# Constant products of TensorE between and behind the sums of squares of four LayerNorms

## What was changed

Behind each of the first seven sums of squares of a norm TensorE multiplies the 128x128 identity by 320 columns of the constants into bank 5, in float32, and nothing reads the result. Behind the eighth sum nine more such products stand, except in the last norm of the kernel. The products wait for no semaphore and signal none.

```diff
+            def keep_busy(n):
+
+                for _ in range(n):
+                    pe.matmul(PS[5][:, 0:T], C("ident"), con[:, 0:T], start=True, stop=True)
+
             def ln(l, w):
                 k, n0 = 8, ln_at(l, w)
...
                     pe.wait_ge(ln_sq, n0 + m + 1)
                     pe.matmul(PS[7][:, 0:T], ones(), sqx[:, m, :], start=(m == 0), stop=(m == k - 1))\
                         .then_inc(ln_sqs, 1)
+                    if m < k - 1:
+                        keep_busy(1)
+                if (l, w) != (DEPTH - 1, 2):
+                    keep_busy(9)
```

## The program it belongs to

```python
def layer_norm(x, g, b):
    xf = x.astype(jnp.float32)
    mu = jnp.mean(xf, -1, keepdims=True)
    var = jnp.mean(jnp.square(xf - mu), -1, keepdims=True)
    return ((xf - mu) * lax.rsqrt(var + LN_EPS) * g.astype(jnp.float32) + b.astype(jnp.float32)).astype(x.dtype)

for l in range(DEPTH):
    m, ... = token_mixers(x, ...)
    x = layer_norm(DEEPNORM_ALPHA * x + m, ln1_g[l], ln1_b[l])
    f = swiglu(...) if l % 2 == 0 else moe_swiglu(...)
    x = layer_norm(DEEPNORM_ALPHA * x + f, ln2_g[l], ln2_b[l])
```

## Where the time went without the edit

| | before |
|---|---|
| time, median of 3 runs | 1764.94 us (1764.79 to 1766.91) |
| profiled execution: its time, its span | 1761.52 us, 1759.7 us |
| TensorE products, busy | 1555.0 us (88%) |
| VectorE, busy | 1153.0 us (66%) |
| ScalarE, busy | 813.4 us (46%) |
| GpSimd, busy | 828.7 us (47%) |
| chain that ended last | TensorE 47%, VectorE 29%, GpSimd 10%, issue 9%, ScalarE 4% |
| granted TensorE clock, mean | 0.929 |

### Profiler output for the unedited kernel

The page is one execution under the profiler, slowest core; times in us unless marked ns, Lnnn a source line. Parts: engine busy times, 40 slices in busy tenths (PEclk is TensorE's granted clock), DMA queues, the critical chain, the costliest instruction groups (busy, mean ns, idle before and its releaser), DMA issues.

```text
span 1759.7 us, 22898 instructions
## 1 busy us (share of the span) xinstructions
PE 1555.0 (88%) x8707; PEld 1361.5 (77%) x8707; DVE 1153.0 (66%) x1564; ACT 813.4 (46%) x1352; POOL 828.7 (47%) x414
## 2 busy tenths in 40 slices
PE   7798888899799999688988898888999899899885
PEld 6687787787699999567888788765878778778774
DVE  6779786557611011686979844855787688688774
ACT  4544443532333243353534434322666566567653
POOL 4457565426376667343756642440343244234332
PEclk9999899989899999898998997996999999999987
DMA  5222223312355453322222332233687588588771
GB/s 230 96 96 75 70 72 101 144 48 90 121 165 160 130 159 106 123 72 96 77 85 81 95 127 72 72 133 114 217 324 291 199 308 304 200 301 306 262 253 41
DMA packets 57523, 264.66 MB, mean 150 GB/s; under 512 B 9024, under 2 KB 9664, under 8 KB 48448
## 3 DMA queue, kind: packets, MB, share of 16 engines
q1 hardware_dynamic: 57408, 263.11, 43.3%
HBM read 254.54 MB, written 8.54 MB: 150 GB/s over the span
## 4 chain that ended last, share of the span: by engine, by line
PE 47%; DVE 29%; POOL 10%; issue 9%; ACT 4%; DMA 1%; POOLq 0%; ACTq 0%; DVEq 0%; SPq 0%
POOL fl L528 7%; PE ps L1320 6%; PE ps L1321 6%; PE ps L1322 6%; DVE cacc L1565 6%; PE ps L1025 5%; PE ps L1026 4%; PE ps L1027 4%; PE ps L1293 3%; DVE ml L1907 2%; DVE kT L1473 2%; DVE qT L1473 2%; DVE pw L1538 1%; DVE G L1810 1%; POOL ml L592 1%
## 5 line engine op out<-in xcount | busy, mean ns | idle before, releaser
L548 POOL TENSOR_TENSOR Wl<-raw,Wh 128x1024 fp32r<-128x1024 f32 x138 | 344.5, 2500 | 351.3 <-ACT Wh L619 351.0
L1025 PE MATMUL ps<-Xh,Wl 128*128 128x320 f32 x976 | 335.0, 343 | 49.1 <-POOL Wl L548 31.4
L1907 DVE TENSOR_TENSOR ml<-mraw,mh 128x1408 fp32r<-128x1408 f32 (+1 forms) x160 | 299.4, 1892 | 105.1 <-ACT mh L910 104.5
L592 POOL TENSOR_TENSOR ml<-mraw,mh 128x1408 fp32r<-128x1408 f32 (+1 forms) x56 | 184.9, 3302 | 363.5 <-ACT mh L910 363.5
L910 ACT ACTIVATE mh<-mraw 128x1408 fp32r<-128x1408 f32 (+1 forms) x216 | 268.4, 1252 | 112.5 <-PE ps L1322 109.1
L1026 PE MATMUL ps<-Xl,Wh 128*128 128x320 f32 x976 | 314.1, 322 | 0.0
L1027 PE MATMUL ps<-Xh,Wh 128*128 128x320 f32 x976 | 313.8, 322 | 0.0
L1025 PEld LDWEIGHTS ps<-Xh,Wl 128*128 128x128 f32 x976 | 195.5, 200 | 76.3 <-POOL Wl L548 43.1
L528 POOL TENSOR_TENSOR fl<-fraw,fh 128x1024 fp32r<-128x1024 f32 (+1 forms) x60 | 158.8, 2652 | 88.2 <-ACT fh L857 88.2
L1026 PEld LDWEIGHTS ps<-Xl,Wh 128*128 128x128 f32 x976 | 195.6, 200 | 0.3
L1027 PEld LDWEIGHTS ps<-Xh,Wh 128*128 128x128 f32 x976 | 194.6, 199 | 0.0
(11 more groups left out here) (336 smaller groups left out, 3151.7 us busy)
## 6 DMA issues: line engine op xcount, KB each, us to landing
mraw<-w_moe SPq DMA_DIRECT2D x128, 704.0 KB, 6.3
raw<-w_mix SPq DMA_DIRECT2D x68, 1024.0 KB, 4.9
mraw<-w_moe SPq DMA_DIRECT2D x88, 512.0 KB, 4.3
fraw<-w_ffn SPq DMA_DIRECT2D x44, 512.0 KB, 3.5
fraw<-w_ffn SPq DMA_DIRECT2D x16, 704.0 KB, 4.0
Ss<-st_delta SPq DMA_DIRECT2D x2, 2048.0 KB, 9.1
o_delta_s<-Ss SPq DMA_DIRECT2D x8, 512.0 KB, 2.6
X<-x SPq DMA_DIRECT2D x2, 640.0 KB, 5.7
```

Source lines behind the costliest of these rows:

```text
L548: pool.tensor_tensor(Wl[:, n % 3, :], raw[:, b % 3, u % 2, :], Wh[:, n % 3, :].bitcast(f32), ALU.subtract).then_inc(w_lo, 1)
L592: pool.tensor_tensor(ml[:, n % MS, 0:w], mraw[:, n % MRAW, 0:w], mh[:, n % MS, 0:w].bitcast(f32), ALU.subtract).then_inc(m_lop, 1)
L1025: pe.matmul(out, wl, xh, start=start, stop=False)
L1907: dve.tensor_tensor(ml[:, n % MS, 0:w], mraw[:, n % MRAW, 0:w], mh[:, n % MS, 0:w].bitcast(f32), ALU.subtract).then_inc(m_lod, 1)
```

## A guess before measuring

TensorE was taken to end each norm's sums; 14.9 us added over four norms less 1.0 us returned gave +13.9 us on 1764.9 us, so 1779 us, range 1774.5 to 1782.5.

## On the chip

Change in run time: +0.83%.

The change makes the kernel slower: 1781.29 us median (1778.51 to 1783.29) against 1764.87 us (1763.81 to 1772.72), six runs each, a ratio of 1.0083 with a 95% interval of 1.0062 to 1.0104.

What follows compares the result with a forecast made beforehand.

Steps and rivals of the forecast that it cites:

- The main cause: In each norm's sums of squares: TensorE ends this stretch, so a product between two sums delays all later ones.
- Its size: Between the sums: seven added products are fourteen passes of 0.267 us, 3.7 us each norm, 14.9 us over four norms.
- The clock at the sums: In the norms' sums: clock rises at the same moment as before, so added passes again cost 3.7 us each norm.
- The return behind the norms: Next stages' products at a higher clock: some 0.3 us at the last tile's end, 0.7 us at the router.
- the overrun of 0.7 us: Ahead of the router: the nine products behind the sums, 4.8 us, overrun the 4.06 us there by 0.7 us.
- The strongest way to a faster kernel: Added passes hide between the sums, three stretches behind norms run in half the time: 1756 us; chance of faster 0.05.

## Review

### Why the prediction was right

The prediction was 1779 us with a range of 1774.5 to 1782.5; measured were 1781.29 us.

**The main cause held: the products between the sums delay the norm.** The prediction took TensorE to be what ends this stretch, so that a product between two sums delays the square root and all that stands behind it. After the change the squares of the second norm are ready at 720.77 us, the last sum starts at 727.18, and ScalarE waits 7.14 us for it, where it waited 1.88 us before. With the seven products per norm alone the kernel was 0.77% slower (0.54% to 1.01%). With the nine behind alone it was 0.28% quicker (0.08% to 0.48%). With fourteen products between instead of seven the norms, from VectorE's subtraction to its reciprocal, grew by another 3.78, 5.27, 3.73 and 3.77 us; timed beside each other, both with the nine products behind, two products between cost 28.9 us over none.

**Its size held: fourteen passes of 0.267 us, 3.7 us a norm, 14.9 us in all.** Each product is two passes in the trace, so seven products are fourteen. Measured against the run with only the nine products behind, whose sums started at the same level of the clock, the four norms cost 3.71, 3.58, 3.78 and 3.73 us, 14.8 us in sum.

**The clock at the sums was taken to rise at the same moment as before; in one of the four norms it did not.** The second norm had the full clock in the profile before (1.00, 6.12 us) and 0.85 in the profile after (11.39 us), which adds 1.6 to 1.7 us there to the 3.6 to 3.7 us of the passes. With sums unchanged and only products behind them, that norm was granted 0.78 and took 7.81 us, and with nine products of only 8 columns behind 1.00 and 6.13 us. The level there changes from execution to execution without the products between; it is no effect of the change that these runs show.

**The return behind the norms was put at 1.0 us; it measured 0.2.** The prediction held that VectorE paces the next stage, so that a higher clock returns 0.3 us at the end of a tile row and 0.7 us at the router. Behind the first norm, ScalarE's first activation on the feed-forward's products comes 478.19 - 460.70 = 17.49 us after the square root before, and 486.03 - 468.53 = 17.50 us after it with the change: nothing came back. Yet the clock was higher there: in the first 4 us of that stage it was granted 0.57 before and 0.84 after, while VectorE was busy 4.00 us of 4.00 both times. In all seven traces this time is 17.48 to 17.50 us, at granted clocks from 0.50 to 0.84. At the router, from the square root to the copy of the logits, 1194.56 - 1184.48 = 10.08 us became 1212.21 - 1202.36 = 9.85 us (9.85 or 9.86 us in the four traces with nine wide products behind the norms, 9.90 to 10.08 us in the three without). There the products began straight behind the constant ones and took 5.08 us instead of 6.01, but they began 0.7 us later relative to the square root (1207.10 - 1202.36 = 4.74 us, before 1188.51 - 1184.48 = 4.03 us): the overrun of 0.7 us that the prediction read there came true, and it had left it out of its sum. Behind the second norm the clock did not even stay up: from 735.2 to 739.2 us, the first 4 us of the next stage, it was granted 0.50 as before, after a wait of 2.51 us behind the nine products. The pacing by VectorE was right, and even the small allowance was too high.

**One term was missing: 2.3 us came back in the dense feed-forward stage, for another reason than the clock.** It took 250.30 us before and 248.00 us after, and the gain lies where the second of its loop's two passes begins: VectorE waits 8.73 us there before and 6.46 us after. The kernel before moves eight packets of program code in the second pass of that stage's loop, with 2.2 us of waits at TensorE's weight loads; after the change it moves none. With nine products of only 8 columns behind the norms, which keep TensorE busy for 2.07 us in place of 5.01, the stage takes 248.03 us as well, without those transfers.

**The sum, and some luck.** 14.8 us in the norms, less 2.3 in the feed-forward stage and 0.2 at the router, make 12.3 us, where the prediction had 13.9. The medians differ by 16.4 us; the timed ratio of 1.0083 is 14.6 us with an interval of 10.9 to 18.4, which holds both sums. So the prediction's number lies nearer to the measured one than its terms deserve: the return that was put too high and the return that was missed partly cancel, and the rest, 2 to 4 us, lies within how far executions differ by themselves. The first mixer, ahead of every changed instruction, took 4.2 us longer in the profiled execution after, at a clock of 0.92 against 0.94, and six runs of the kernel before spread from 1763.81 to 1772.72 us. The strongest way to a faster kernel, the products hiding in waits between the sums and the stages behind running in half the time, failed on both halves: TensorE's sums ran without a break, so there were no such waits, and the stages behind are paced by VectorE.

The Trainium skill, "TensorE: Matmul & The Clock Gate", section "What's actually happening", says that the array's clock is held at half until activity releases it. The traces agree as to the levels: behind the second norm, from 724 to 728 us, it was granted 0.50 before, after 7.34 us of waiting. By that alone filling the waits should pay. Ahead of the router the nine wide products did raise the clock: the products there were granted 1.00 in all four traces with them and 0.73 to 0.76 in the three without, and 0.2 us came back. Behind the first norm it was 0.84 with the whole change, but 0.58 with the nine products alone, and behind the second it stayed at 0.50. Behind neither norm did the stage wait for TensorE.

### What to carry to other kernels

Work that fills an engine's idle time is free only where the engine waits for someone else; before putting it between two instructions, read whether the next one's operand was ready before the engine was. Here, before the change, ScalarE had the last square ready at 715.24 us and TensorE's sums ran on without a break until 717.08 us, so TensorE was the one waited for, and every added pass was paid in full. A higher clock returns time only in stages that TensorE paces, so read who releases its first products behind the wait: behind the first norm, where VectorE makes a tile every 0.92 us, a granted clock of 0.84 in place of 0.57 gave nothing back. And compare stages of equal clock: two traces of the same instructions differed by 6.5 us in the first mixer (453.42 and 459.91 us).

### What the runs showed of the hardware

- A loop's second pass can cost transfers of its own code: 8 packets on the instruction queue and 2.2 us of waits in the kernel before, none with nine more products ahead of it, be they 320 or 8 columns wide, and again 8 packets and a wait of 2.9 us with seven more. Why seven and nine differ is not shown.
- Shorter filler can be dearer than longer: with constant products of 8 columns between the sums, two norms ran at a granted clock of 0.59 and took 12.5 us, where products of 320 columns had 0.85 and took 11.4 us. This stands on a single execution.
- The clock of the same instructions is not the same twice: the second norm's sums had 1.00 or 0.78, the first norm's 0.78 or 0.63, at 6.1 or 7.8 us and 7.7 or 9.2 us.
